# Powers of the state-space output matrix on VectorE between the softmaxes, kernel build at the fifth score, chunk products one projection later

### Which function is being tuned?

```python
h = _rmsnorm(x, norm1[l])
proj = h @ w_in[l]                       # q, k, v (768 each), u (512), gates (2048)
...
q = _rope(_rmsnorm(q, q_norm[l])); k = _rope(_rmsnorm(k, k_norm[l]))
y_attn = _dilated_attention_mixer(q, k, v) @ w_attn_branch[l]
# S5, in each of two directions, 32 groups of 16 channels, 64 states each:
ab_re = mag * jnp.cos(li * dt); ab_im = mag * jnp.sin(li * dt)
... associative_scan of s[t] = ab * s[t-1] + f * (B u[t]) ...
y = y + einsum(s_re, c_re) - einsum(s_im, c_im)
...
mixed = gates[:, :, 0] * y_attn + gates[:, :, 1] * y_ssm
x = x + mixed @ w_out[l]
x = x + _moe(_rmsnorm(x, norm2[l]), ...)  # top 4 of 32 experts, 1024 wide
```

### What does the change do?

The powers are computed on VectorE, one step after each of the softmaxes 0 to 3, in place, with one buffer instead of two; GpSimd keeps only the change of sign ahead of them. The copy of power 0 follows the last projection, and those of powers 1 to 4 go into the score rounds 1 to 4. The second half of the forward scan moves ahead of softmax 0, and the two halves of the backward scan and the two rotations out move with the rest. `k` moves from round 0 to round 4, the first of the Toeplitz copies (`t_copy`) with it, and the other three to round 5. The chunk products `s1` start after projection 2 instead of projection 1.

```diff
--- before.py
+++ after.py
@@ -121,8 +121,8 @@
         pchain = rest[:, KT * SEQ + 4 * 2048 + 16 * P + 3072:][:, 0:27 * 160]
         PCH = pchain.rearrange("p (v n) -> p v n", v=27)
         coef = part(rest, 27136, 512).rearrange("p (g h r s) -> p g h r s", g=2, h=2, r=2)
-        Vd = [part(gT_flat, 1024 * i, 1024).rearrange("p (k r c) -> p k r c", k=NDK, r=2) for i in range(2)]
-        Vt = [part(gT_flat, 2048 + 1024 * i, 1024).rearrange("p (k r c) -> p k r c", k=NDK, r=2) for i in range(2)]
+        Vd = part(gT_flat, 3072, 1024).rearrange("p (k r c) -> p k r c", k=NDK, r=2)
+        Vt = [part(CT_flat, 1024 + 1024 * i, 1024).rearrange("p (k r c) -> p k r c", k=NDK, r=2) for i in range(2)]
         qkT = qkT_flat.rearrange("p (n t) -> p n t", n=12)
         gain1 = part(qkT_flat, 0, D)
         Bn = part(qkT_flat, D, 1024).rearrange("p (r k c) -> p r k c", r=2, k=NDK)
@@ -218,26 +218,28 @@
         steps = []
         for j in range(10):
             steps.append(("qkv", j // 2, j % 2))
-            if 1 <= j < 5:
-                steps += [("s1", 2 * (j - 1)), ("s1", 2 * (j - 1) + 1)]
+            if 2 <= j < 6:
+                steps += [("s1", 2 * (j - 2)), ("s1", 2 * (j - 2) + 1)]
             if j in (4, 5):
                 steps.append(("qk_square", j - 4))
             if j == 5:
                 steps.append(("qk_std", 0))
-            if j >= 5:
-                steps.append(("v_copy", j - 5))
+            if j == 9:
+                steps.append(("v_copy", 0))
         steps += [("gate", 0), ("qkT", 0), ("qkT", 1)]
         for i in range(8):
             steps.append(("scores", i))
+            if 1 <= i <= CH:
+                steps.append(("v_copy", i))
             if i == 6:
                 steps.append(("y", 0))
             else:
                 steps.append(("gate", i + 1 if i < 6 else i))
             steps.append(("pt", i))
-            if i == 0:
-                steps.append(("k", 0))
-            if 1 <= i < 5:
-                steps.append(("t_copy", i - 1))
+            if i == 4:
+                steps += [("k", 0), ("t_copy", 0)]
+            if i == 5:
+                steps += [("t_copy", 1), ("t_copy", 2), ("t_copy", 3)]
             if i == 7:
                 steps.append(("branch", 0))
             if i % 2:
@@ -405,7 +407,7 @@
             sp.dma_start(part(V_flat, 0, 4096), a["b_tr"]).then_inc(S["bt_in"], 16)
             load_unit(4)
             sp.dma_start(gmask, consts["gmask"]).then_inc(S["c_in"], 16)
-            sp.dma_start(part(gT_flat, 0, 1024), a["c_tr"]).then_inc(S["c_in"], 16)
+            sp.dma_start(part(gT_flat, 3072, 1024), a["c_tr"]).then_inc(S["c_in"], 16)
 
             load_unit(5)
             load_unit(6)
@@ -548,7 +550,7 @@
                     for d in range(2):
                         for g in range(2):
                             h, n = slice(HD * g, HD * g + HD), 32 * (4 - i if d else i) + 16 * g
-                            ins = copy(Vm[h, NKK * d:NKK * d + NKK, :, n:n + 16], Vd[i % 2][h, NKK * d:NKK * d + NKK])
+                            ins = copy(Vm[h, NKK * d:NKK * d + NKK, :, n:n + 16], Vd[h, NKK * d:NKK * d + NKK])
                     ins.then_inc(S["v_copied"], 1)
                 elif kind == "t_copy":
                     if i == 0:
@@ -586,7 +588,7 @@
                 elif kind == "gate":
                     j = JOB_GATE[i]
                     act.wait_ge(S["proj_done"], j + 1)
-                    if i == 0:
+                    if i == 6:
                         act.wait_ge(S["v_copied"], CH + 1)
                     copy(gT[:, 2 * i:2 * i + 2, :], banks[4 + j % 2][:, :]).then_inc(S["proj_copied"], 1)
                 elif kind == "scores":
@@ -868,6 +870,18 @@
                 link(V.reciprocal(rinv[:, i:i + 1], rsum[:, i:i + 1]))
                 V.tensor_scalar(pr, pr, rinv[:, i:i + 1], None, ALU.mult).then_inc(S["probs_ready"], 1)
 
+            ab_re, ab_im = (PAR[:, n, :].unsqueeze(2).to_broadcast([P, NDK, 32]) for n in (3, 4))
+
+            def v_power(n):
+
+                flat = Vd.rearrange("p k r c -> p k (r c)")
+                dve.wait_ge(S["v_dense"], n)
+                V.tensor_tensor(Vt[0].rearrange("p k r c -> p k (r c)"), flat, ab_re, ALU.mult)
+                link(V.tensor_tensor(Vt[1].rearrange("p k r c -> p k (r c)"), flat, ab_im, ALU.mult))
+                dve.wait_ge(S["v_copied"], n)
+                V.tensor_tensor(Vd[:, :, 0, :], Vt[0][:, :, 0, :], Vt[1][:, :, 1, :], ALU.add)
+                V.tensor_tensor(Vd[:, :, 1, :], Vt[0][:, :, 1, :], Vt[1][:, :, 0, :], ALU.subtract).then_inc(S["v_dense"], 1)
+
             dve.wait_ge(S["table_fwd"], 1)
             for n in range(4):
                 rotate_in(n)
@@ -881,17 +895,22 @@
             qk_norm()
             qk_rotate(0)
             qk_rotate(1)
+            scan(0, NKK // 2, NKK)
             softmax(0)
-            scan(0, NKK // 2, NKK)
+            v_power(1)
+            scan(1, 0, NKK // 2)
             softmax(1)
-            scan(1, 0, NKK // 2)
+            v_power(2)
+            scan(1, NKK // 2, NKK)
             softmax(2)
-            scan(1, NKK // 2, NKK)
+            v_power(3)
             softmax(3)
+            v_power(4)
+            softmax(4)
             rotate_out(0)
-            softmax(4)
+            softmax(5)
             rotate_out(1)
-            for i in range(5, 8):
+            for i in range(6, 8):
                 softmax(i)
 
 
@@ -1090,18 +1109,7 @@
             pool.wait_ge(S["w_ready"], 2)
             nc.gpsimd.memset(V_flat, 0.0)
             pool.wait_ge(S["c_in"], 32)
-            nc.gpsimd.tensor_scalar(Vd[0][:, :, 1, :], Vd[0][:, :, 1, :], -1.0, None, ALU.mult).then_inc(S["v_dense"], 1)
-            ab_re, ab_im = (PAR[:, n, :].unsqueeze(2).to_broadcast([P, NDK, 32]) for n in (3, 4))
-            for n in range(1, CH + 1):
-                old, new = Vd[(n - 1) % 2], Vd[n % 2]
-                flat = old.rearrange("p k r c -> p k (r c)")
-                pool.wait_ge(S["v_dense"], n)
-                nc.gpsimd.tensor_tensor(Vt[0].rearrange("p k r c -> p k (r c)"), flat, ab_re, ALU.mult)
-                link(nc.gpsimd.tensor_tensor(Vt[1].rearrange("p k r c -> p k (r c)"), flat, ab_im, ALU.mult))
-                if n >= 2:
-                    pool.wait_ge(S["v_copied"], n - 1)
-                nc.gpsimd.tensor_tensor(new[:, :, 0, :], Vt[0][:, :, 0, :], Vt[1][:, :, 1, :], ALU.add)
-                nc.gpsimd.tensor_tensor(new[:, :, 1, :], Vt[0][:, :, 1, :], Vt[1][:, :, 0, :], ALU.subtract).then_inc(S["v_dense"], 1)
+            nc.gpsimd.tensor_scalar(Vd[:, :, 1, :], Vd[:, :, 1, :], -1.0, None, ALU.mult).then_inc(S["v_dense"], 1)
 
             pool.wait_ge(S["moe_in"], 16 * 9)
             for t in range(TT):
```

### Where does the old version spend its time?

The page is one execution under the profiler, slowest core; times in us unless marked ns, Lnnn a source line. Parts: engine busy times, 40 slices in busy tenths (PEclk is TensorE's granted clock), DMA queues, the critical chain, the costliest instruction groups (busy, mean ns, idle before and its releaser), DMA issues.

```text
span 1243.4 us, 14772 instructions
## 1 busy us (share of the span) xinstructions
PE 1159.3 (93%) x5808; PEld 544.2 (44%) x5808; DVE 430.4 (35%) x810; ACT 214.3 (17%) x393; POOL 90.1 (7%) x86
## 2 busy tenths in 40 slices
PE   5699799999999999999999998999998989999997
PEld 5356677865434343433333333333333434333333
DVE  7879455337222322222222222232322222222222
ACT  3414333302101110111111011101110111111010
POOL 3866000002000000000000000000000000000000
PEclk9899799999999999999999999999999999999999
DMA  9824111767699999999999999999999999999994
GB/s 344 256 69 170 69 68 68 264 207 328 287 426 426 429 428 429 429 426 429 427 429 429 429 428 429 429 428 429 427 429 429 428 429 429 429 429 428 429 428 180
DMA packets 48145, 444.47 MB, mean 357 GB/s; under 512 B 7792, under 2 KB 9968, under 8 KB 23184
## 3 DMA queue, kind: packets, MB, share of 16 engines
q1 hardware_dynamic: 47392, 441.65, 85.4%
q10 hardware_dynamic: 720, 2.36, 0.8%
HBM read 442.68 MB, written 1.31 MB: 357 GB/s over the span
## 4 chain that ended last, share of the span: by engine, by line
PE 58%; DMA 35%; DVE 3%; POOL 2%; ACT 2%; issue 0%; SPq 0%; ACTq 0%; DVEq 0%; POOLq 0%
PE bank L1398 23%; DMA ring<-w_gate_up 20%; DMA rest<-w_gate_up 12%; PE bank L1414 9%; PE bank L1252 4%; PE bank L1364 4%; PE bank L1371 4%; PE bank L1221 2%; PE bank L1297 2%; PE bank L1405 2%; DMA ring<-coef_rows 1%; PE bank L1291 1%; PE bank L1242 1%; ACT rest L496 1%; PE bank L1268 1%; PE bank L1177 1%
## 5 line engine op out<-in xcount | busy, mean ns | idle before, releaser
L1398 PE MATMUL bank<-ring,rest 128*64 128x512 f32 x1536 | 356.3, 603 | 17.7 <-DMA ring<-w_gate_up 17.4
L1398 PEld LDWEIGHTS bank<-ring,rest 128*64 128x64 f32 x1536 | 109.7, 139 | 239.9 <-issue 197.9
L496 ACT ACTIVATE rest<-bank 128x256 f32<-128x256 f32 (+2 forms) x198 | 94.3, 492 | 548.5 <-PE bank L1405 331.0
L1414 PE MATMUL bank<-ring,rest 128*64 128x512 f32 x768 | 175.4, 598 | 0.0
L1398 PE MATMUL bank<-rest 128*64 128x512 f32 x512 | 126.5, 605 | 17.1 <-DMA rest<-w_gate_up 17.1
L1034 DVE COPY rest<-bank 64x512 f32<-64x512 f32 x32 | 21.9, 683 | 318.3 <-PE bank L1414 318.3
L1009 DVE TENSOR_SCALAR rest<-bank 64x512 f32<-64x512 f32 x64 | 43.7, 683 | 178.2 <-PE bank L1398 178.2
L655 ACT ACTIVATE rest<-rest 64x512 f32<-64x512 f32 x64 | 40.0, 625 | 364.8 <-DVE rest L1009 364.8
L1364 PE MATMUL bank<-rest 128*128 128x128 f32 x544 | 95.7, 307 | 1.3 <-DVE rest L999 1.3
L1364 PEld LDWEIGHTS bank<-rest 128*128 128x128 f32 x544 | 74.2, 199 | 44.8 <-issue 40.5
L1414 PEld LDWEIGHTS bank<-ring,rest 128*64 128x64 f32 x768 | 50.8, 136 | 88.8 <-issue 85.0
(11 more groups left out here) (252 smaller groups left out, 814.1 us busy)
## 6 DMA issues: line engine op xcount, KB each, us to landing
ring<-w_gate_up SPq DMA_DIRECT2D x96, 2048.0 KB, 25.5
ring<-w_down SPq DMA_DIRECT2D x48, 2048.0 KB, 28.7
rest<-w_gate_up SPq DMA_DIRECT2D x32, 2048.0 KB, 25.5
rest<-w_down SPq DMA_DIRECT2D x16, 2048.0 KB, 28.7
ring<-w_in SPq DMA_DIRECT2D x19, 1024.0 KB, 7.9
ring<-w_out SPq DMA_DIRECT2D x4, 1024.0 KB, 6.0
rest<-b_tr SPq DMA_DIRECT2D x1, 2048.0 KB, 17.7
ring<-coef_rows ACTq DMA_DIRECT2D x1, 2048.0 KB, 17.3
```

The lines of the kernel that those rows point to most:

```text
L496: copy = lambda o, i, **k: nc.scalar.activation(o, i, ACT.Copy, **k)
L1398: ins = mm(banks[4 + ch][CAP * half:CAP * half + CAP, :], here[:, kt, CAP * b:CAP * b + CAP], slot(q, kt)[:, D * half + 512 * ch:D * half ...
L1414: ins = mm(banks[7][CAP * half:CAP * half + CAP, :], acT[:, kt, :], w[:, 512 * half:512 * half + 512], start=kt == 0, stop=kt == KT - 1)
```

### How fast was the old version?

| | |
|---|---|
| median of 3 runs | 1245.1 us (1238.99 to 1245.63) |
| the profiled execution | 1245.24 us, its span 1243.4 us |
| mean granted TensorE clock | 0.979 of full speed |
| busy: TensorE matmul | 1159.3 us (93%) |
| busy: VectorE | 430.4 us (35%) |
| busy: ScalarE | 214.3 us (17%) |
| busy: GpSimd | 90.1 us (7%) |
| chain that ended last | TensorE 58%, DMA 35%, VectorE 3%, GpSimd 2%, ScalarE 2% |
| HBM read | 442.68 MB, 357 GB/s over the span |

### What was predicted before the run?

One core's chain ahead of the experts (projections, rotation, eight score rounds) was taken to set the time, with expert-weight streaming after it. First scores -13.5, clock -3, late copies +3.5 gave -13: 1232 us, range 1224 to 1240.

### What happened to the run time?

New time over old: 0.9904, so faster.

| | before | with the change |
|---|---|---|
| median | 1241.16 us (5 runs, 1238.99 to 1245.63) | 1231.47 us (5 runs, 1230.56 to 1232.26) |
| the profiled execution's span | 1243.4 us | 1230.2 us |
| mean granted TensorE clock | 0.979 | 0.986 |

The ratio is 0.9904, with a 95% interval of 0.988 to 0.9928: 1.0% faster, about 10 us by the medians and 13.2 us between the two profiled executions.

The account below looks back on a forecast made before the run.

Parts of the forecast that it names:

- A projection moved into TensorE's wait for the chunk weights ends the projections 7 us earlier, and that counts: Ahead of the experts: one 7.1 us projection fills TensorE's 11.6 us wait, so projections end near 109 instead of 116 us.
- GpSimd beside VectorE nearly doubles the rotation's operations: Rotation of q and k: an operation takes 1.76 us alone, 3.46 beside GpSimd; with GpSimd silent it ends near 118.
- ScalarE is no longer held in copies of powers while TensorE waits for its copies: Before the first scores: ScalarE leaves the copies of powers during which TensorE waited 6.7 us for the transposes' copies.
- The clock comes back behind the wait that goes, perhaps 3 us: Gate projection after the transposes' wait: 9.6 us instead of 7.1 at low clock; perhaps 3 us more come back.
- The power steps cost nothing on VectorE: Between softmaxes: four steps of some 3.7 us, each with 6 us or more to spare and 3 us slack, add nothing.
- The late copies of the kernel build hold back the state output by 3.5 us: End of the kernel build: three Toeplitz copies, 7.8 us, follow the fifth transposed softmax and delay the state output 3.5 us.
- The sum: Whole kernel: -13.5 for the first scores, -3 for the clock, +3.5 for late copies make -13, or 1232 us.
- What is saved ahead of the experts reaches the end nearly whole: Expert stage: streaming of expert weights starts when the stage ahead lets go, so microseconds saved there reach the end nearly whole.

### Why was the prediction right, and which of its terms were off?

The main cause: two things that the first scores wait for both come earlier. GpSimd's power steps no longer run beside the rotation of q and k on VectorE, which fell from 30.8 to 17.9 us, and one projection now fills TensorE's wait for the weights of the chunk products (the products that bring the inputs into the states). The first scores started at 121.6 instead of 135.3 us. With GpSimd made busy beside the rotation again, on memory that nothing else reads, the changed kernel took 1250.3 us instead of 1231.5; that is above the kernel before, since it also keeps the new wait ahead of the state output.

**A projection moved into TensorE's wait for the chunk weights ends the projections 7 us earlier, and that counts.** It held, with 6.0 us instead of 7, since the chunk products started 1.1 us later, and only together with the shorter rotation. With the chunk products put back behind the second of the ten projections, the changed kernel took 1238.9 us, 7.5 more. The same move made alone in the kernel before gave 1239.2 against 1243.7 us, a ratio of 0.9979 (0.9954 to 1.0004), not distinguishable from nothing: TensorE was early, then stood 12.1 us instead of 6.7, and the first scores started where they had. The first scores need both the end of TensorE's queue and the end of the rotation. Before, these lay at 123 and 131 us; the change brought both to about 118. With the rotation alone shortened the first scores came 6.2 us earlier, with the queue alone not at all, with both 13.7 us (13.5 were forecast).

**GpSimd beside VectorE nearly doubles the rotation's operations.** It held: with GpSimd silent the multiplication of 1536 elements took 1.75 us in both halves, where the second had taken 3.46, and those of 768 took 0.95 where they had taken 1.9 to 2.7 while GpSimd worked. With 28.5 us of GpSimd work put beside it the rotation took 33.8 us. The predicted end was near 118 us, the measured 117.9, with a slip in between: two halves of 9.2 us from 100.7 give 119.1, but a half took 8.95 and the rotation began at 100.0. Nor did all four power steps run beside the rotation, as the prediction has it: two and a half did, the others were done 14 us before it began. The Trainium skill, page "SBUF — State Buffer", section "SBUF: two separate sides", says that VectorE and GpSimd share a port pair under an exclusive lock held for a whole instruction, and that an operation of VectorE with two SBUF inputs takes part in it against a GpSimd operation that reads SBUF. By that rule two such operations that meet should each take about as long as both together, and the trace of the kernel before roughly agrees: beside each other one operation on VectorE took 2.66 us and the GpSimd ones of those microseconds 2.5 to 2.6, against 0.95 and 1.9 for the same ones apart, 2.9 in sum.

**ScalarE is no longer held in copies of powers while TensorE waits for its copies.** TensorE's wait of 6.7 us before the transposes of q and k is down to 0.3. How much this alone was worth stays open: before, ScalarE's last copy of a power ended at 129.6 and the rotation at 131.4, so either of the two would have held the scores, and lifting it alone wasn't tried. The load added on GpSimd, with ScalarE free, brought a wait of 12.3 us there: the slow rotation is enough by itself.

**The clock comes back behind the wait that goes, perhaps 3 us.** Somewhat low. The first scores and the gate projection behind them took 3.8 us less (1.56 and 7.17 us instead of 2.92 and 9.60). Another gate projection, which had taken 8.86 us before at a granted clock of 0.81, took 7.17, which is 1.7 us less; but no long wait stood ahead of it, and in the kernel whose copies of the kernel build were spread over the rounds a gate projection took 8.86 us again, at the same clock. What lowers the clock there stays open, and these 1.7 us can't be counted to the change. Nor are the 3.8 us a fixed price of a wait: in the kernel before with the projection moved alone, scores and gate projection ran at full speed behind a wait of 12.1 us.

**The power steps cost nothing on VectorE.** Held: 3.7 us each, and no wait of TensorE for VectorE appeared in the score rounds. The second softmax started 0.2 us late, well inside the 2.9 us that its round had to spare.

**The late copies of the kernel build hold back the state output by 3.5 us.** The wait was 3.52 us, but the price was 5.3: the granted clock fell at this wait too (0.80 over the wait and the 2.5 us behind it, 0.52 over these 2.5 alone), and the state output took 10.6 us instead of 8.9. With the chunk products put back, and with GpSimd made busy, the wait was 3.52 us again and the state output took 10.4 and 10.6. With the copies spread over the idle stretches of ScalarE's rounds, the wait was gone, the first expert started 5.5 us earlier and the kernel took 1226.6 us.

**The sum.** That 1232 us was forecast and 1231.5 measured is in part luck. The late copies cost 1.8 us more than forecast, and 2.5 us more clock came back, of which 1.7 were not the change's. And the forecast counted down from 1245.1 us, the median of the first three times of the kernel before; over five it is 1241.2, and over the 25 beside the experiments 1243.7.

**What is saved ahead of the experts reaches the end nearly whole.** Held: the first expert product started 14.1 us earlier and the span ended 13.2 us earlier. The experts' stage is bound by its weights (415 and 416 GB/s with the DMA engines 98% busy) and only starts sooner.

The medians lie 9.7 us apart and not 13, within the interval of 8.9 to 14.9 us that the ratio gives. The kernel before scatters by 6.6 us over five executions and by 11.6 over 25, the changed one by 1.7 over five. The scatter goes with the granted clock: it was 0.986 in the fastest of the 25 and 0.975 in the slowest. Which stretches lose the clock wasn't shown; the changed kernel with the chunk products put back has no long wait before the scores and still scatters by 7.1 us.

### What carries over to other kernels?

When two engines must both arrive before a third can go on, price a change by the later of the two: here neither half of the change was worth an amount clear of zero, and both together 1%. Work that is put on an idle GpSimd isn't free while VectorE has two-input work on the critical path: 24 us of it lengthened that work by 13 us. Moved to VectorE's own idle stretches it cost 15 us of busy time there, and VectorE's other instructions took 18 us less. And look at what a new wait does to TensorE's clock: 3.5 us of waiting cost 5.3.

### What did the runs show of the hardware?

The low clock outlives the wait by a time that can't be read off the wait. The stretches of the kernel before: the wait before the transposes, and the 13 us behind it (columns: stretch, its length, busy time of TensorE, of its weight loads, of VectorE, ScalarE and GpSimd, granted clock, DMA share, GB/s).

```profile
124.00:135.00 11.00, 3.91 (x18) 3.01 (x16) 7.41 (x6) 6.22 (x11) 3.03 (x2) 0.75 0.00 0
135.00:148.00 13.00, 12.70 (x42) 10.10 (x43) 5.80 (x22) 2.77 (x5) 0.00 (x0) 0.69 0.00 1
```

The kernel before with the chunk products moved alone:

```profile
118.00:131.00 13.00, 0.91 (x9) 0.68 (x8) 12.90 (x8) 5.14 (x10) 8.99 (x4) 0.64 0.00 0
131.00:135.00 4.00, 3.65 (x16) 2.88 (x16) 0.48 (x1) 2.42 (x5) 0.00 (x0) 0.50 0.00 0
135.00:148.00 13.00, 12.66 (x169) 11.18 (x172) 5.81 (x22) 4.07 (x7) 0.00 (x0) 0.99 0.22 74
```

The changed kernel with GpSimd busy beside the rotation, behind its wait of 12.3 us and the transposes:

```profile
136.50:148.00 11.50, 11.36 (x40) 9.11 (x41) 7.16 (x15) 2.41 (x5) 0.00 (x0) 0.75 0.00 0
```

A wait of 6.7 us left the mean clock of the next 13 us at 0.69, between the levels of 1.2 and 2.4 GHz; after one of 12.1 us it was at half speed for the 4 us of transposes and full from the scores on; after one of 12.3 us it was at half speed for the transposes and still at 0.75 from the scores on. The scores and the gate projection behind the wait of 6.7 us were 3.8 us slower than behind the one of 12.1. And in the changed kernel the 3.5 us ahead of the state output were enough:

```profile
195.90:202.00 6.10, 2.58 (x49) 2.49 (x52) 2.91 (x6) 4.78 (x15) 0.00 (x0) 0.80 0.00 0
```

So two profiles of such kernels can differ by 4 us through the clock alone, and a smaller difference between them is better taken from the starts of the same work than from the spans.
